# Hybrid decoder step on eight cores: three PSUM banks for queries and keys, values evicted ahead of the exponentials, joined low halves on POOL

## The diff under test

POOL writes the low half of a weight item in one operation of 128x1024 instead of two of 128x512, for items 28 to 41 and 54 to 81. The four queries and four keys of layer 0 rotate over banks 0, 6 and 1. The two value tiles are evicted ahead of the first exponential in layer 0, each giving its bank free by its own semaphore event. The gain of the third input item moves from VectorE to ScalarE. Ahead of the KV items, the two gains come later in VectorE's program, ScalarE makes x1n_raw earlier, and the first KV item starts with half of kvn_lo, waiting for the second at k = 4.

```diff
--- before.py
+++ after.py
@@ -290,7 +290,7 @@
 
         sq_done, mem_tree, tree, tree_top, ss_done, rt_done, r_ready = (sem(n) for n in "sq_done mem_tree tree tree_top ss_done rt_done r_ready".split())
 
-        wu_g, wu_hi, wu_lo0, wu_lo, wu_lo_dve, x_hi, x_lo0, x_lo = (sem(n) for n in "wu_g wu_hi wu_lo0 wu_lo wu_lo_dve x_hi x_lo0 x_lo".split())
+        wu_g, wu_g_act, wu_hi, wu_lo0, wu_lo, wu_lo_dve, x_hi, x_lo0, x_lo = (sem(n) for n in "wu_g wu_g_act wu_hi wu_lo0 wu_lo wu_lo_dve x_hi x_lo0 x_lo".split())
         u_done, u_ev, conv0, conv, uc_ready, g_done, act_own, act_done, a2_ready, m1_ready, q2_ready, root_done, b_ready, scan_done, carried = (
             sem(n) for n in "u_done u_ev conv0 conv uc_ready g_done act_own act_done a2_ready m1_ready q2_ready root_done b_ready scan_done carried".split())
 
@@ -320,7 +320,11 @@
 
         def bank_of(p):
 
-            return U[2] if p == P_Q0 + 1 else m.bank[p % 2]
+            return (U[1], U[2], U[0])[p % 3] if p < P_M0 + NMH else m.bank[p % 2]
+
+        def in_bank_ahead(p):
+
+            return p - 3 if p < P_M0 + NMH else p - 2 if p != P_M0 + NMH + 1 else p - 4
 
         def full(eng, p):
 
@@ -556,18 +560,18 @@
                 mm(SS[:, 0:n], m.ones[:, :], m.sqt[(KT - 1) % 2][:, 0:n], start=False, stop=True).then_inc(ss_done, 1)
 
             def bank_free(p):
-                if p < 2:
+                if p < 3:
                     pe.wait_ge(uc_ready, STEPS - 2 + p)
                 else:
-                    pe.wait_ge(emptied[p % 2], p // 2)
-                    if p == 3:
-                        pe.wait_ge(uc_ready, STEPS)
+                    full(pe, in_bank_ahead(p))
 
             def item(j, p, lo, hi, n, o=0):
 
                 bank_free(p)
                 low_ready(pe, j)
                 for k in range(KT):
+                    if j == J_KV and k == 4:
+                        pe.wait_ge(n_lo[KVN], 2)
                     s = j % SLOTS
                     for q, (a, b) in enumerate(((m.w_hi, hi), (m.w_hi, lo), (m.w_lo, hi))):
                         last = mm(bank_of(p)[:, 0:n], a[s][:, k, :], b[:, k, o:o + n], start=(k == 0 and q == 0), stop=(k == KT - 1 and q == 2))
@@ -772,7 +776,7 @@
                 if t == 0:
                     over_residual(0)
 
-            pe.wait_ge(n_lo[KVN], 2)
+            pe.wait_ge(n_lo[KVN], 1)
             for i in range(2):
                 item(J_KV + i, P_KV + i, m.kvn_lo, m.kvn_hi, NF)
             pe.wait_ge(n_lo[X1N], 1)
@@ -806,7 +810,14 @@
                 f(m.x_hi[c % 2][:, half(h), 0:n], m.x_raw[c % 2][:, half(h), 0:n], ACT.Copy).then_inc(x_hi, 1)
 
             def input_weights(i):
-                act.wait_ge(wu_g, i + 1)
+                if i == 2:
+                    w_loaded(act, i)
+                    for k in range(KT):
+                        last = f(m.w_raw[i][:, k, :], m.w_raw[i][:, k, :], ACT.Copy, scale=prm(k, R_G))
+                    last.then_inc(wu_g_act, 1)
+                    act.wait_ge(wu_g_act, 1)
+                else:
+                    act.wait_ge(wu_g, i + 1 - (i > 2))
                 f(m.w_hi[i][:, :, :], m.w_raw[i][:, :, :], ACT.Copy).then_inc(wu_hi, 1)
 
             def weights(j):
@@ -888,9 +899,10 @@
                     if l == 0:
                         act.wait_ge(r_ready, SS_MEM)
                     p = (P_M0, P_M1)[l] + NMH + b
-                    f(m.V[:, b, :], m.bank[p % 2][:, :], ACT.Copy, scale=m.rm[:, M + b:M + b + 1] if l == 0 else 1.0).then_inc(mv_ev, 1)
-                    act.wait_ge(mv_ev, 2 * l + b + 1)
-                    act.sem_inc(emptied[p % 2], 1)
+                    f(m.V[:, b, :], m.bank[p % 2][:, :], ACT.Copy, scale=m.rm[:, M + b:M + b + 1] if l == 0 else 1.0).then_inc(emptied[p % 2], 1)
+                for b in range(2):
+                    full(act, (P_M0, P_M1)[l] + NMH + b)
+                act.sem_inc(mv_ev, 2)
 
             def result(j, p, dst, scale=1.0):
                 arrived(act, j)
@@ -1028,8 +1040,8 @@
             roots(END)
             for t in range(8):
                 weights(J_M0 + t + AHEAD)
+            memory_values(0)
             exponential(0, 0)
-            memory_values(0)
             gate_phase(0)
             root_table()
             for n in range(KT):
@@ -1043,10 +1055,12 @@
                 if t == 1:
                     rms(SS_X1, m.rs[1][:, 0:NF])
                 if t in (3, 4):
-                    normed_high(KVN, m.kvn_hi, m.kvn_raw, t - 3)
-                if t in (4, 5):
-                    for k in range(4 * t - 16, 4 * t - 12):
+                    if t == 3:
+                        normed_high(KVN, m.kvn_hi, m.kvn_raw, 0)
+                    for k in range(4 * t - 12, 4 * t - 8):
                         f(m.x1n_raw[:, k, :], m.kvn_raw[:, k, W:NF], ACT.Copy, scale=prm(k, R_G + 1)).then_inc(n_raw[X1N], 1)
+                    if t == 3:
+                        normed_high(KVN, m.kvn_hi, m.kvn_raw, 1)
                 if t == 7:
                     memory_values(1)
                     act.wait_ge(n_raw[X1N], KT)
@@ -1227,7 +1241,7 @@
                 arrived(v, J_M0 + t)
                 if t == 0:
                     v.wait_ge(r_ready, SS_MEM)
-                tt(m.KT[:, t, :], m.bank[p % 2][:, 0:M], m.rm[:, 0:M], ALU.mult).then_inc(emptied[p % 2], 1)
+                tt(m.KT[:, t, :], bank_of(p)[:, 0:M], m.rm[:, 0:M], ALU.mult).then_inc(emptied[p % 2], 1)
                 full(v, p)
                 v.sem_inc(mk_ev, 1)
 
@@ -1406,7 +1420,6 @@
             v.wait_ge(x_hi, 2)
             low(m.x_lo[0][:, 6:8, :], m.x_raw[0][:, 6:8, :], m.x_hi[0][:, 6:8, :], x_lo0)
             inverse(1, m.rs[0][:, :])
-            gain(2)
             for n in range(END):
                 c, i = divmod(n, KT)
                 if i == 0 and 0 < c <= NPRE:
@@ -1461,15 +1474,15 @@
                         normed(MEM[1], m.mn_raw[1], m.mn_raw[1][:, k, :], R_MG + 1, m.rm[:, 0:M], k)
             inverse(SS_X1, m.rs[1][:, 0:NF])
             v.wait_ge(r_ready, SS_X1)
-            stream_gain(J_KV)
 
             for h in range(2):
                 tt(m.kvn_raw[:, half(h), :], m.x1[:, half(h), :], over_tiles(m.rs[1][:, 0:NF], half(h)), ALU.mult).then_inc(n_raw[KVN], 1)
-            stream_gain(J_KV + 1)
+            stream_gain(J_KV)
             for h in range(2):
                 v.wait_ge(n_hi[KVN], h + 1)
                 v.wait_ge(n_raw[X1N], 4 * h + 4)
                 low(m.kvn_lo[:, half(h), :], m.kvn_raw[:, half(h), :], m.kvn_hi[:, half(h), :], n_lo[KVN])
+            stream_gain(J_KV + 1)
             v.wait_ge(n_hi[X1N], 1)
             low(m.x1n_lo[:, :, :], m.x1n_raw[:, :, :], m.x1n_hi[:, :, :], n_lo[X1N])
             rotate(0, J_KV, P_KV, NF, 1.0, m.kT[:, :])
@@ -1510,8 +1523,8 @@
                 if j < J_END and j not in LOW_BY_DVE:
                     s = j % SLOTS
                     g.wait_ge(w_hi, j + 1)
-                    for h in range(2):
-                        last = tt(m.w_lo[s][:, half(h), :], m.w_raw[s][:, half(h), :], m.w_hi[s][:, half(h), :].bitcast(F32), ALU.subtract)
+                    for e in ([half(0), half(1)] if j < J_O0 + 4 or J_M1 + 6 <= j < J_Q1 + 8 else [slice(0, KT)]):
+                        last = tt(m.w_lo[s][:, e, :], m.w_raw[s][:, e, :], m.w_hi[s][:, e, :].bitcast(F32), ALU.subtract)
                     last.then_inc(w_lo, 1)
 
             def x_low(c, h):
```

## The computation

```
hn = rmsnorm(x, norm_g[l])
u, g_main, q_mem, g_mem = split(hn @ w_in[l])
# layer 0: y = rglru(causal_conv(u))
# layer 1: k, v = split(rmsnorm(x, kv_norm_g) @ w_kv); y = sink_attend(rope(u), rope(k), v)
mk, mv = split(rmsnorm(mem_prompt, mem_norm_g[l]) @ w_mem_kv[l])
om = mem_attend(q_mem, mk, mv)
x += concat([y * silu(g_main), om * silu(g_mem)]) @ w_out[l]
return rmsnorm(x, final_g), states, keys, values
```

## Where the time went without the edit

| | |
|---|---|
| median of three runs | 618.92 us |
| profiled execution | 618.67 us, span 616.9 us on its slowest core |
| TensorE matmuls busy | 584.8 us (95%) |
| VectorE busy | 432.3 us (70%) |
| ScalarE busy | 413.5 us (67%) |
| POOL busy | 475.6 us (77%) |
| granted TensorE clock, mean by core | 0.985 to 0.991 |
| shares of the chain that ended last | PE 63%, DVE 15%, ACT 8%, POOL 7% |
| POOL w_lo of the streamed weights | 154 operations of 128x512, mean 1444 ns |

### Its profile

How to read it: one execution, slowest core, us unless ns; L and a number is a source line. 1 busy time by engine, 2 the same in 40 slices (tenths; PEclk the granted TensorE clock), 3 DMA queues, 4 the chain that set the end, 5 groups by cost and what they waited for, 6 DMA issues and landing times.

```text
span 616.9 us, 9885 instructions; the slowest of 8 cores (613.8 to 616.9 us)
## 1 busy us (share of the span) xinstructions
PE 584.8 (95%) x3684; PEld 519.6 (84%) x3684; DVE 432.3 (70%) x658; ACT 413.5 (67%) x694; POOL 475.6 (77%) x408
## 2 busy tenths in 40 slices
PE   8989999999999899879799999999899999998994
PEld 7868888888888688778698999999799988888993
DVE  6998769989979999987577576502832568988113
ACT  5578998998998799972666555434745437776541
POOL 1799389699599489999954799998899924566492
PEclk9999999999999999989899999999989989999998
DMA  8800300300300422326525353536565533232402
GB/s 254 291 0 2 113 2 0 113 2 0 105 1 1 138 75 96 103 71 223 185 69 187 135 158 108 176 137 207 171 181 187 190 109 104 69 103 70 122 16 70
DMA packets 19296, 66.95 MB, mean 109 GB/s; under 512 B 2480, under 2 KB 4400, under 8 KB 18864
## 3 DMA queue, kind: packets, MB, share of 16 engines
q1 hardware_dynamic: 19248, 66.32, 32.8%
HBM read 62.86 MB, written 3.46 MB: 108 GB/s over the span
## 4 chain that ended last, share of the span: by engine, by line
PE 63%; DVE 15%; ACT 8%; POOL 7%; issue 5%; DMA 1%; DVEq 0%; SPq 0%; ACTq 0%; POOLq 0%
PE bank L573 21%; PE bank L484 18%; PE bank L729 14%; PE bank L536 4%; DVE w_raw L1083 1%; DVE uc L1174 1%; ACT P L923 1%; POOL m L1593 1%; PE bank L662 1%; POOL w_lo L1514 1%; POOL carry L1597 1%; POOL a L1575 1%; DVE rstd L1103 1%; PE bank L680 1%; DVE P L1283 1%
## 5 line engine op out<-in xcount | busy, mean ns | idle before, releaser
L1514 POOL TENSOR_TENSOR w_lo<-w_raw,w_hi 128x512 fp32r<-128x512 f32 x154 | 217.7, 1444 | 49.0 <-ACT w_hi L826 49.0
L484 PE MATMUL bank<-x_hi,w_hi 128*128 128x420 f32 (+1 forms) x312 | 114.4, 367 | 0.4 <-POOL w_lo L1500 0.3
L484 PE MATMUL bank<-x_hi,w_lo 128*128 128x420 f32 (+1 forms) x312 | 109.4, 351 | 0.0
L484 PE MATMUL bank<-x_lo,w_hi 128*128 128x420 f32 (+1 forms) x312 | 109.3, 350 | 0.0
L826 ACT ACTIVATE w_hi<-w_raw 128x1024 fp32r<-128x1024 f32 x82 | 84.6, 1049 | 24.7 <-DVE w_raw L1090 12.6
L1174 DVE SCALAR_TENSOR_TENSOR uc<-bank,prm,uc 128x416 f32<-128x416 f32 (+1 forms) x120 | 77.0, 641 | 5.2 <-ACT uc L856 2.4
L484 PEld LDWEIGHTS bank<-x_hi,w_hi 128*128 128x128 f32 x312 | 58.5, 188 | 23.6 <-issue 21.7
L1575 POOL TENSOR_TENSOR a<-aa 128x416 f32<-128x416 f32 (+1 forms) x40 | 39.7, 993 | 31.3 <-ACT bank L849 31.2
L842 ACT ACTIVATE thr<-bank,dvp 64x416 f32<-64x416 f32 (+1 forms) x80 | 48.0, 600 | 21.0 <-PE bank L536 20.2
L729 PE MATMUL bank<-z_hi,w_hi 128*128 128x388 f32 (+1 forms) x192 | 60.3, 314 | 0.6 <-POOL z_lo L1500 0.3
L484 PEld LDWEIGHTS bank<-x_lo,w_hi 128*128 128x128 f32 x312 | 58.6, 188 | 1.4 <-issue 0.5
(11 more groups left out here) (218 smaller groups left out, 1519.7 us busy)
## 6 DMA issues: line engine op xcount, KB each, us to landing
w_raw<-in_w SPq DMA_DIRECT2D x90, 512.0 KB, 3.4
x_raw<-in_x SPq DMA_DIRECT2D x8, 840.0 KB, 6.5
mn_raw<-in_mem_T SPq DMA_DIRECT2D x2, 1024.0 KB, 5.5
x_raw<-in_x SPq DMA_DIRECT2D x2, 784.0 KB, 5.4
x_res<-in_x_res SPq DMA_DIRECT2D x1, 1552.0 KB, 6.9
out_y<-y SPq DMA_DIRECT2D x4, 260.0 KB, 2.8
ks<-in_cache_k SPq DMA_DIRECT2D x2, 512.0 KB, 4.6
vs<-in_cache_v SPq DMA_DIRECT2D x2, 512.0 KB, 6.2
```

The source lines that it names most:

```text
L484: last = mm(U[n % 3][:, 0:w], a[i][:, k, :], b, start=(k == 0 and q == 0), stop=(k == KT - 1 and q == 2))
L1514: last = tt(m.w_lo[s][:, half(h), :], m.w_raw[s][:, half(h), :], m.w_hi[s][:, half(h), :].bitcast(F32), ALU.subtract)
```

## On the chip

The changed kernel takes 633.92 us (median of four, 632.94 to 634.37) against 619.21 us of the kernel before beside it: 14.7 us slower, where the forecast had been 613.8 us. In each of its five executions two to eight cores show a mean granted clock of 0.935 to 0.94, in pairs that differ from one execution to the next. Of the 24 executions of the kernel before in this study, 2 had cores with a mean under 0.95. So the lower clock has to be explained with the change.

The account below looks back on a forecast made before the run. The kernel was taken as bound by TensorE, busy 584.8 of 616.9 us. Terms 1.0 + 0.8 + 1.7 + 1.2 = 4.7 us plus 0.4 for clock took 5.1 off 618.92: 613.8 us, range 610.3 to 616.8.

Parts of the forecast that it names:

- The start: TensorE's 1.6 us wait for the first convolved tile: moving one gain multiply from VectorE to ScalarE saves 1.0 us.
- Queries and keys: Layer 0: the third bank removes 3.3 us of query waits, but POOL's low half of the third key item leaves 0.8 us.
- The early eviction of layer 0's values: Values taken ahead of the exponential free the first bank near 300.0 instead of 302.4: another 1.7 us.
- The joined POOL operations: POOL's low halves of weights: no gain claimed, as POOL computes the same elements and TensorE waited for them once, 0.8 us.
- the KV wait: Before the shared KV items: the 2.9 us wait and 1.7 us of slow clock go; the later gain leaves 1.2 us.
- The strongest way to no gain: Later exponential and x1n_lo open gaps over 2 us, each costing 1.7 us of lower clock; POOL takes the rest: 619.5 us.

## Review

### Why the prediction was wrong

The main cause: in front of the shared KV items TensorE now stands still for 5.1 us instead of 2.9 us on every core, and after that standstill a part of the cores runs at a granted clock of 0.81 almost to the end. With the standstill filled by 40 matmuls whose result nobody reads and nothing else changed, the kernel took 618.67 instead of 633.92 us and no core fell in ten executions. With the kernel before and 1.95 us more of ScalarE's work at this place, it took 635.13 instead of 619.78 us.

- **The start was right.** Taking one gain off VectorE was forecast at 1.0 us. The first gate products start at 32.02 instead of 33.05 on core 7, and 0.8 us earlier in the mean of the eight cores.
- **Queries and keys had the right mechanism and were sized too high.** The forecast was that the third bank removes 3.3 us of waits, that POOL's low half of the third key item takes most of it back, and that 0.8 us is left. The waits are gone, but POOL's limit came at the first key item: TensorE waits 3.6 us for its low half, ready at 272.10 instead of 273.11 on core 7, no earlier than the start gave. Behind that wait this core ran at 0.50 for some 5 us, and its first value item began 0.6 us earlier than before, less than the start had given. In the mean of the eight cores 0.3 of the 0.8 us came.
- **The early eviction of layer 0's values was right.** It was forecast at 1.7 us. The first gate item starts 2.7 us earlier in the mean of the eight cores, 1.7 of it behind the start of the value items. On core 7 it starts at 299.46 instead of 302.42, after a wait of 1.4 instead of 3.7 us and at full clock, where before it had run at half the clock; five cores still stand 2.3 to 2.5 us there and run slower for some us behind it. At the end of layer 1's value items TensorE was 3.1 us ahead (440.9 against 443.9, means), where these three terms had given 3.5.
- **The joined POOL operations were right: nothing on the path.** One takes 2427 ns in the mean, and of the halves before the median took 1295. In both kernels the matmuls of core 7 wait for POOL's low halves of streamed weights only ahead of 273 us, where none is joined.
- **The step that failed is the KV wait.** It was said that the 2.9 us wait in front of the KV items goes, with the slow clock behind it, since half of kvn_lo (the low half of the normed input of these items) is ready earlier; with what the moved gain takes back this was to bring 1.2 us. Instead the wait grew to 5.1 us. The profile put that wait down to kvn_lo, ready at 447.38, but the first KV item writes the bank of the values of the memory, and ScalarE emptied its two banks from 447.08 to 448.37, so that the first was free just ahead of the start at 447.80. The prediction followed the moved gain to x1n_hi and x1n_lo, and passed over the eviction that stands ahead of them in ScalarE's program, behind the weight copy that needs this gain. ScalarE stood 4.2 us for the gain and evicted from 445.06 on. So this term was a loss of 2.2 us: of the 3.1 us ahead, 0.9 was left when the first KV item started (446.0 against 446.9, means).
- **The strongest way to no gain named standstills with slow clock behind them, but other ones and at a small price.** It put them at the later exponential and x1n_lo, over 2 us each, with 1.7 us of slow clock behind: 619.5 us. The standstill grew at the KV items. The price, taken from one stretch of 0.79 over 8 us in the kernel before, is of the size of what the six cores without 0.81 lost: 171.3 us from the first KV item on instead of 168.7. For the standstill of 5.1 us there was a second price that no row of the kernel before showed, 14 us on the cores that fell. With only the reordering ahead of the KV items put into the kernel before, the two prices separate: 622.42 us in the one execution where no core fell, 635.29 us and more in the five others, 619.78 us for the kernel before.
- **Without that step the kernel is faster, by about what was forecast.** With the reordering ahead of the KV items undone and the rest of the change left, the kernel took 616.52 us (0.9933 of the kernel before), and with only the gain of the second KV item put back ahead of kvn_lo 614.9 us (0.9918). The forecast of 613.8 us was 0.9917 of its 618.92; since the queries and keys gave less than their term, that the sum comes out so near is in part luck.

Why a standstill of 5.1 us is followed by 0.81 and one of 2.9 us is not, and which pairs of cores it takes, stays open. Length may not be all: in the same trace all eight cores stand 3.6 us in front of the first key item, seven of them run at 0.50 behind it, and none falls to 0.81. The share of the standstill itself and of the half clock behind it was not separated, and a standstill of 5 us at another place was not tried. The cores restart within 5 us of each other (443.5 to 448.6, each counted from its own first instruction), and whether their common restart matters was not tried either.

### What to carry to other kernels

When an operation is moved back in one engine's program, list everything behind the instruction that waits for it on the other engine, evictions that free a bank above all: the cost of the move is in that list. Where a wait is put down to one engine and another event ends within half a microsecond of it, treat both as the reason, because removing one alone gains nothing. On a kernel that keeps all cores dense, keep TensorE's standstills short or filled with matmuls that nobody reads; the same 5 us filled and unfilled differ here by 15 us, at the one place that was tried.

### What the runs showed of the hardware

- A granted clock of 0.81 came behind a standstill of 4.8 to 5.2 us in 15 of 17 executions of three kernels (the changed one, the kernel before with only the reordering ahead of the KV items, the kernel before with 1.95 us more of ScalarE's work there), judged by cores with a mean clock under 0.95; one execution of each is traced. Of 43 executions of the other kernels, which stand there for 0.3 to 2.9 us in their traces, 4 had such cores; none of these four is traced. In three of them the slow cores have means of 0.82 to 0.87, lower than a fall at this place gives (0.935 to 0.94), so their clock was low before it too. Three of them were among the 11 executions on a second chip.
- The fall comes late: core 7 restarted at 445.73, ran at half the clock until shortly before 452, at 1.00 to 454, and only then went to 0.81, which it held until 616, near the end of the matmuls. The eight cores that fell in the three traced executions did so 7 to 9 us after their restart, having been back at 1.00 for some 3 to 5 us.
- It takes cores in pairs (6 and 7; 0 and 1; 2 and 3 with 6 and 7 in the traces), in other executions both pairs of a die or all eight cores, and the pairs change from one execution to the next.
- 40 matmuls of 128x256 whose result nobody reads took 4.95 us and kept the clock at 1.00 on all eight cores through the place where the unfilled standstill had been followed by 0.50 on each of them.
